# Hybrid SSM and conformer layer on 8 cores: the SSM input u made in three groups instead of two, with the SSM inputs and run steps at other places of the order

## The chip, the cores and the metric

The kernel runs on the 8 cores of one Trainium2 chip, one program on each, with nothing exchanged between them. Each core takes one prompt (2048 tokens and 16 meta tokens) and 16 of the 128 sampled sequences (8 tokens each). The time is device microseconds of the slowest core. The notes below name the engines as the profile does: PE (TensorE, matmuls; PEld is its weight loads), ACT (ScalarE), DVE (VectorE), POOL (GpSimd) and SP (SyncE, which mainly issues DMAs; so do ACT and POOL).

## The reference, cut to what matters

```python
def trunk_layer(x, h0_re, h0_im, conv_buf, p):
    proj = x @ p['w_in'] + p['b_in']
    u, cg = proj[..., :1024], proj[..., 1024:3072]
    gate_a, gate_b = sigmoid(proj[..., 3072:4096]), sigmoid(proj[..., 4096:])
    y, h_re, h_im = s5_scan(u, h0_re, h0_im, ...)       # 64 groups of 16 channels, a complex state of 64 each
    z = gelu(y)
    pa = (z * sigmoid(z @ p['w_glu'] + p['b_glu'])) @ p['w_a_out']
    glu = cg[..., :1024] * sigmoid(cg[..., 1024:])
    hist = concatenate([conv_buf, glu], axis=1)
    new_buf = hist[:, -30:]
    cv = silu(layer_norm(causal_depthwise_conv(hist, p['conv_w'], p['conv_b'])))   # width 31
    pb = cv @ p['w_b_out'] + p['b_b_out']
    mix = (gate_a * pa + gate_b * pb) @ p['w_o'] + p['b_o']
    x = layer_norm(ALPHA * x + mix)
    x = layer_norm(ALPHA * x + squared_relu_mlp(x))
    return x, h_re, h_im, new_buf
```

## The kernel before, in words

A core's 2192 rows are cut into five token tiles: four of 440 and one, tile 4, of 432, which holds the 128 sampled tokens. All of the order is written out by hand, in the same nested loops for each engine, and semaphores join them. A place in it is a pair such as ("G3", 5), the sixth step of tile 3's GLU. The stages, in order of time, are:

- entry LayerNorm, and **G0** to **G4**, the GLU of each tile: eight steps, each of two 8-matmul products (`dense_xb`) into two PSUM banks, a sigmoid on ACT and a product on DVE (`glu`), and a store of the result to HBM scratch (`gsc`; tile 4's sampled part to `sgsc`).
- **U0** and **U1**: u for a group of tiles (`u_chunk`). The state is spread over four shifts of the tokens, so its matmuls are 32 wide, four side by side in the array. U0 makes tiles 0 and 1 behind G1 in 16 chunks (two blocks of 32 channels, 220 columns each), U1 tiles 2, 3 and 4 behind G4 in 32 chunks (one block, 328 columns). Even chunks are evicted by ACT, odd ones by DVE. `us_store` writes u to `usc`.
- **C**: the convolution, 40 steps (8 channel blocks by 5 tiles). Its input is read back from `gsc` and `sgsc` by `x4_load`, 12 DMAs of 2.7 MB for a block, into one of two buffers. ACT evicts.
- then gate_b (GB), the conv's output product (BO), gate_a (GA), the SSM output (SO), and the rest, with the MLP last.

Across U0 to C runs the SSM's recurrence, tile by tile. `ssm_in(t, w)` makes a quarter of tile t's scan input XH: two banks of 32 small matmuls with a 1 MB weight tile `win(t, w)`, which is loaded from scratch for every quarter. Before ACT and DVE overwrite the quarter of XH, they wait until POOL has finished the scan of that half for tile t - 1 and copy it out. `run_step(t, h, l)`, l = 1 to 4, makes the recurrence inside runs of five steps, on DVE, for half h; then `scan_carry(t, h)` on POOL carries it over the runs. The table SSM_IN says at which place each quarter stands, RUN_STEP the same for the run steps.

The weight tiles `win` of tiles 0 and 1 lie in the buffers WB and WA and are issued by SP; those of tiles 2 to 4 lie in one buffer, S2 (a third of WSL). The first is issued by SP and each later one by ACT, once the matmuls of the quarter before are done (line 1560). S2 also holds the conv cache rows (CSO) until their 17 stores, `ncv_s` and `ncv_p`, have read it (lines 951 and 952). SP issues in program order, and so a wait there holds all that is behind it. The six PSUM banks are handed out in one fixed order (`bank_plan`), so PE runs at most six banks ahead of the evictions.

Of the kernel before, what the change touches and what calls it, by code (L numbers as in the profile page):

```python
# [252 lines left out]
def bank_plan():  # L253
# [43 lines left out]
    glu(3)  # L297
    glu(4)
    u(1)
# [37 lines left out]
def build():  # L337
# [307 lines left out]
    P_TR, P_U, P_GLU, P_SI, P_CV = sig("p_tr", 2), sig("p_u", 64), sig("p_glu"), sig("p_si"), sig("p_cv", 40)  # L645
# [4 lines left out]
    A_SQE, A_TR, A_U, A_SG, A_SI, A_CV = sig("a_sqe", 1), sig("a_tr", 1), sig("a_u", 32), sig("a_sg"), sig("a_si", 4), sig("a_cv", 40)  # L650
# [5 lines left out]
    D_VAR, D_XN, D_TR, D_U, D_GLU, D_SI = sig("d_var", 1), sig("d_xn", 1), sig("d_tr", 1), sig("d_u", 32), sig("d_glu"), sig("d_si", 4)  # L656
# [21 lines left out]
    ost_out = [dma(f"ost_out{i}") for i in range(6)]  # L678
# [3 lines left out]
    us_out = [dma("us_out0"), dma("us_out1")]  # L682
# [15 lines left out]
    def evacuated(key):  # L698
# [4 lines left out]
        if kind == "u":  # L703
            return (A_U, D_U)[i % 2].at(0, (16 * t + i) // 2)
# [20 lines left out]
    def ost(i):  # L725

        i = i % 6
# [40 lines left out]
    def sp_program():  # L768
# [41 lines left out]
        def win_load(t, w):  # L810
# [7 lines left out]
            elif (t, w) == (2, 0):  # L818
                load("s2", ("win", 2, 0), winsc[0], cv_out.last())
# [20 lines left out]
        def after_ssm_in(stage, k):  # L840
# [7 lines left out]
            if t < 2:  # L848
                win_load(t, w)
# [14 lines left out]
        def x4_load(c, part):  # L864
# [6 lines left out]
            elif c == 0 and part == 0:  # L871
                SP.wait_ge(*P_SI.at(1, 7))
# [88 lines left out]
        load("s1", ("cw", 1), cwsc[1], P_U.at(0, 47), AT["cw", 1])  # L961
# [1425 lines left out]
```

## Time and profile before

| | us |
|---|---|
| median of the three runs shown | 1628.21 |
| the three runs | 1541.91, 1665.45, 1628.21 |
| the profiled execution | 1536.16 |
| span of its slowest core (core 5) | 1535.1 |
| spans of all cores | 1509.6 to 1535.1 |
| PE busy | 1286.7 (84%) |
| DVE busy | 880.6 (57%) |
| ACT busy | 469.3 (31%) |
| POOL busy | 397.1 (26%) |

The busy shares are means over the whole span. The change touches the stretch from 230 to 480 us, so the rows further down are all of that stretch but for two that price a kind of instruction. In a row of the trace "<-" behind a bracket names what ended the idle time. Where a row groups several instructions, "x32" is their count and the second number the time from the first's start to the last's end.

### The profile page before, as it was taken

What the parts mean: (1) busy time and instruction counts of PE and PEld (TensorE: products, weight loads), DVE (VectorE), ACT (ScalarE), POOL (GpSimd) and SP (SyncE); (2) the same over time, 40 slices, a digit from 0 to 9 for tenths busy, and PEclk for the clock granted to TensorE, in tenths of its full rate; (3) what the DMA queues carried; (4) which work ended last, traced back from release to release, by engine and by line L of the source; (5) the groups of instructions that cost most, each with busy time, mean ns of one, the idle gap of its engine ahead of it and who ended that gap; (6) DMA issues with size and microseconds to landing.
All of it is one profiled execution on the core that took longest, in us unless ns stands there. A gap on an engine that the chain in (4) does not pass through costs nothing.

```text
span 1535.1 us, 30042 instructions; the slowest of 8 cores (1509.6 to 1535.1 us)
## 1 busy us (share of the span) xinstructions
PE 1286.7 (84%) x11094; PEld 703.3 (46%) x11094; DVE 880.6 (57%) x1646; ACT 469.3 (31%) x836; POOL 397.1 (26%) x607
## 2 busy tenths in 40 slices
PE   2768678867468789799779997898999999999995
PEld 1336445554244344455544544454445445444442
DVE  5674577646354988765125798776332332345875
ACT  2337233222123583156444001123004104203231
POOL 5349075737878800000000000000000000002333
PEclk8889999888789999899789999999999999999986
DMA  9735622398993320274872361002212103103111
GB/s 179 181 106 162 188 68 94 98 296 229 276 259 110 63 50 13 73 191 170 220 184 41 110 174 33 28 1 56 55 28 56 28 14 70 28 4 94 55 69 69
DMA packets 67196, 162.15 MB, mean 106 GB/s; under 512 B 15199, under 2 KB 40991, under 8 KB 58701
## 3 DMA queue, kind: packets, MB, share of 16 engines
q1 hardware_dynamic: 59277, 109.67, 23.2%
q0 software_dynamic: 5040, 36.93, 13.7%
q10 hardware_dynamic: 2736, 13.63, 2.7%
q8 instruction: 91, 1.49, 0.4%
q14 instruction: 52, 0.43, 0.1%
HBM read 159.86 MB, written 38.72 MB: 129 GB/s over the span
## 4 chain that ended last, share of the span: by engine, by line
PE 62%; DVE 14%; DMA 9%; issue 7%; ACT 5%; SPq 3%; DVEq 0%; POOL 0%; ACTq 0%; POOLq 0%
PE PS L1231 20%; PE PS L1249 16%; PE PS L1240 9%; PE PS L1430 4%; PE PS L1263 4%; DMA WSL<-winsc 3%; PE PS L1313 3%; DMA HJ<-hbsc 2%; DMA W<-wall 1%; PE PS L1288 1%; DVE R L2225 1%; SPq L836 1%; ACT CVN L1488 1%; ACT L1488 1%; SPq L876 1%
## 5 line engine op out<-in xcount | busy, mean ns | idle before, releaser
L1249 PE MATMUL PS<-WSL,H 128*128 128x512 bf16 x1088 | 248.0, 386 | 7.9 <-DVE H L2183 7.9
L1044 POOL DMA_DIRECT2D WSL<-wall x26 | 14.6, 564 | 792.6 <-PE PS L1249 314.6
L1488 ACT ACTIVATE H<-PS,VECS 128x432 bf16<-128x432 f32 (+1 forms) x160 | 99.1, 623 | 324.0 <-PE PS L1231 323.9
L1240 PE MATMUL PS<-XB,WSL 128*128 128x440 bf16 (+1 forms) x800 | 162.8, 360 | 35.5 <-ACT G L1488 10.6
L1249 PEld LDWEIGHTS PS<-WSL,H 128*128 128x128 bf16 x1088 | 107.5, 99 | 142.1 <-issue 30.5
L2257 DVE TENSOR_TENSOR R<-PS,R 128x512 f32<-128x512 f32 x136 | 94.0, 691 | 126.1 <-PE PS L1249 126.0
L2183 DVE TENSOR_TENSOR H<-H 128x432 bf16<-128x432 bf16 (+1 forms) x160 | 70.5, 447 | 137.1 <-ACT H L1488 136.7
L1231 PE MATMUL PS<-X,WSL 128*128 128x432 bf16 (+1 forms) x640 | 128.9, 365 | 5.6 <-DVE X L2239 5.6
L1240 PEld LDWEIGHTS PS<-XB,WSL 128*128 128x128 bf16 x800 | 77.6, 99 | 112.2 <-issue 46.7
L1231 PE MATMUL PS<-X,WS 128*128 128x432 bf16 (+1 forms) x640 | 122.1, 352 | 0.0
L1240 PE MATMUL PS<-XB,W 128*128 128x440 bf16 (+1 forms) x480 | 100.0, 361 | 5.7 <-DVE GL L1951 5.7
L1231 PEld LDWEIGHTS PS<-X,WSL 128*128 128x128 bf16 x640 | 64.9, 102 | 68.1 <-issue 15.4
L1231 PEld LDWEIGHTS PS<-X,WS 128*128 128x128 bf16 x640 | 63.3, 99 | 56.8
L1263 PE MATMUL PS<-XB,WSL 128*32 128x220 bf16 (+1 forms) x2048 | 69.9, 295 | 14.6 <-issue 14.2
L1313 PE MATMUL PS<-X,WSL 128*32 128x440 bf16 (+1 forms) x1280 | 70.6, 365 | 13.3 <-DMA X<-sgsc 11.7
L1231 PE MATMUL PS<-CVN,WSL 128*128 128x440 bf16 (+1 forms) x320 | 65.7, 366 | 10.7 <-DVE G L2144 7.8
L1240 PEld LDWEIGHTS PS<-XB,W 128*128 128x128 bf16 x480 | 47.6, 100 | 51.9 <-issue 14.7
L1263 PEld LDWEIGHTS PS<-XB,WSL 128*32 128x32 bf16 x2048 | 58.0, 102 | 23.9 <-issue 17.4
L1053 POOL TENSOR_TENSOR XH<-XH,SCR 128x160 f32<-128x160 f32 (+2 forms) x112 | 63.7, 569 | 16.3 <-POOL XH L1052 0.4
L1249 PE MATMUL PS<-WSL,MX 128*128 128x512 bf16 x272 | 64.3, 378 | 0.0
L1052 POOL TENSOR_TENSOR XH<-XH,SCR 128x160 f32<-128x160 f32 (+2 forms) x112 | 58.9, 526 | 16.1
L1430 PE MATMUL PS<-ZT,WSL 128*128 128x440 bf16 (+1 forms) x320 | 61.7, 353 | 0.8 <-ACT ZT L1487 0.8
(221 smaller groups left out, 1989.4 us busy)
## 6 DMA issues: line engine op xcount, KB each, us to landing
WSL<-wall POOLq DMA_DIRECT2D x26, 1024.0 KB, 9.6
WSL<-winsc ACTq DMA_DIRECT2D x11, 1024.0 KB, 10.2
X<-gsc SPq DMA_DIRECT2D x32, 303.0 KB, 6.9
XS<-xp SPq DMA_DIRECT2D x15, 512.0 KB, 8.6
R<-xp SPq DMA_DIRECT2D x15, 512.0 KB, 5.6
yp<-R SPq DMA_DIRECT2D x15, 512.0 KB, 2.6
X<-gsc SPq DMA_DIRECT2D x32, 220.0 KB, 6.8
WA<-winsc SPq DMA_DIRECT2D x5, 1024.0 KB, 6.1
```

The costliest lines, as they stand in the source:

```text
L836: SP.dma_start(out=H0S[:, 16 * h:16 * h + 16, ri, :], in_=src[:, q].rearrange("p (q s) -> p q s", s=NSEQ)).then_inc(*h0_in[h].inc())
L1052: step(POOL.tensor_tensor(out=x, in0=x, in1=m1, op=ALU.add))
L1053: step(POOL.tensor_tensor(out=x, in0=x, in1=m2[:, :, ::-1, :], op=ALU.add))
L1231: ins = MM(PS[:, b, 0:nt], lhsT=wm[:, kc, o4 * 128:(o4 + 1) * 128], rhs=rhs[:, kc, :], start=(kc == 0), stop=(kc == 7))
L1240: ins = MM(shifts(b, t), lhsT=wm[:, kc, o4 * 128:(o4 + 1) * 128], rhs=x[:, kc], start=(kc == 0), stop=(kc == 7))
L1249: ins = MM(PS[:, b, :], lhsT=cols(act, 128 * r, 128)[:, kc, :], rhs=wm[:, kc, :], start=(kc == 0 and bias is None), stop=(kc == 7))
L1263: ins = MM(PS[32 * s:32 * s + 32, b, qq * n:(qq + 1) * n], lhsT=wmat("in", q // 16)[:, kc, 32 * (q % 16):32 * (q % 16) + 32], rhs=view(XB, ...
L1313: ins = MM(PS[op, b, ns:nt], lhsT=lhsT, rhs=xv[:, jj, TOK0[t] + 4 * g:TOK0[t] + 4 * g + npr], start=(g == 0 and t < LAST), stop=(g == 7), ...
L1430: ins = MM(PS[:, b, 0:NT_OF[t]].rearrange("p (t k) -> p t k", t=TC), lhsT=wm[:, kc, 128 * (oc % 4):128 * (oc % 4) + 128], rhs=zt(t)[:, kc] ...
L1488: return ACT.activation(out=out, in_=in_, func=func, bias=bias, scale=scale)
L2183: TTm(out=h, in0=h, in1=h, op=ALU.mult).then_inc(*D_HD.inc(q, k))
L2257: TTm(out=half(r, h), in0=PS[:, BANK["f2", q, 2 * r + h], :], in1=half(r, h), op=ALU.add).then_inc(*D_F2.inc(q, 2 * r + h))
```

## The change

u is made in three groups: tiles 0 and 1 as before; tiles 2 and 3 in the same form (16 chunks of two blocks, 220 columns) between G3 and G4; tile 4 alone behind G4, in 8 chunks of four blocks with 108 columns. The SSM inputs and run steps of tiles 1 to 4 get new places. The weight tiles of tile 2 move to the buffer WA and are issued by SP. `usc` stores of tiles 2 and 3 go ahead of G4. To make room, GLUS (tile 4's sampled GLU) moves in memory and its load waits for the last weight transposes; one output buffer of the state store falls away. Cut to its core:

```diff
-U_TILES = [(0, 1), (2, 3, 4)]
-U_PER = [2, 1]
-U_CHUNKS = [16, 32]
+U_TILES = [(0, 1), (2, 3), (4,)]
+U_PER = [2, 2, 4]
+U_CHUNKS = [16, 16, 8]
+U_BASE = [0, 16, 32]
+U_GROUP = [0, 0, 1, 1, 2]
...
-SSM_IN |= {("G3", 2): (1, 0), ("G3", 4): (1, 1), ("G4", 2): (1, 2), ("G4", 4): (1, 3)}
-SSM_IN |= {("U1", 16): (2, 0), ("U1", 18): (2, 1), ("U1", 26): (2, 2), ("C", 0): (2, 3)}
-SSM_IN |= {("C", 5): (3, 0), ("C", 7): (3, 1), ("C", 14): (3, 2), ("C", 16): (3, 3)}
-SSM_IN |= {("C", 23): (4, 0), ("C", 25): (4, 1), ("C", 32): (4, 2), ("C", 34): (4, 3)}
+SSM_IN |= {("G3", 1): (1, 0), ("G3", 3): (1, 1), ("U1", 1): (1, 2), ("U1", 3): (1, 3)}
+SSM_IN |= {("U1", 11): (2, 0), ("U1", 13): (2, 1), ("G4", 4): (2, 2), ("G4", 6): (2, 3)}
+SSM_IN |= {("U2", 4): (3, 0), ("U2", 6): (3, 1), ("C", 7): (3, 2), ("C", 9): (3, 3)}
+SSM_IN |= {("C", 17): (4, 0), ("C", 19): (4, 1), ("C", 27): (4, 2), ("C", 29): (4, 3)}
...
+RUN_STEP |= {("G3", 3 + l): (1, 0, l) for l in range(1, 5)}
+RUN_STEP |= {("U1", 4 + l): (1, 1, l) for l in range(1, 5)}
+RUN_STEP |= {("U1", 14): (2, 0, 1), ("U1", 15): (2, 0, 2), ("G4", 0): (2, 0, 3), ("G4", 1): (2, 0, 4)}
+RUN_STEP |= {("G4", 7): (2, 1, 1), ("U2", 0): (2, 1, 2), ("U2", 1): (2, 1, 3), ("U2", 2): (2, 1, 4)}
+RUN_STEP |= {("U2", 7): (3, 0, 1), ("C", 0): (3, 0, 2), ("C", 1): (3, 0, 3), ("C", 2): (3, 0, 4)}
...
     glu(3)
+    u(1)
     glu(4)
-    u(1)
+    u(2)
...
+    K.sb("PAD1", [128, 2 * 7040], mybir.dt.uint8)
     GLUS = K.sb("GLUS", [128, NCH, NSEQ, SROW], BF16)
-    K.sb("PAD1", [128, 21120 - 9984], mybir.dt.uint8)
...
-        PLACE["win", 2, w] = PLACE["win", 3, w] = PLACE["win", 4, w] = S2
+        PLACE["win", 2, w], PLACE["win", 3, w], PLACE["win", 4, w] = WA[:], S2, S2
...
-        i = i % 6
+        i = i % 5
...
             elif c == 0 and part == 0:
-                SP.wait_ge(*P_SI.at(1, 7))
+                SP.wait_ge(*P_SI.at(2, 7))
...
-        for i in range(32):
+        for i in range(8):
             if i > 0:
-                after_ssm_in("U1", i - 1)
+                after_ssm_in("U2", i - 1)
             if i == 2:
...
-                win_load(2, 0)
-            if i == 16:
-                load("s0", ("cw", 0), cwsc[0], P_U.at(0, 16 + 15), AT["cw", 0])
-                for t in (2, 3, 4):
-                    us_store(t, 0)
-            if i in (6, 18):
-                x4_load(i // 18, 0)
-                x4_load(i // 18, 1)
+                x4_load(0, 0)
+                x4_load(0, 1)
+                win_load(3, 0)
+            if i == 5:
+                load("s0", ("cw", 0), cwsc[0], P_U.at(0, U_BASE[2] + 3), AT["cw", 0])
+                us_store(4, 0)
+                x4_load(1, 0)
+                x4_load(1, 1)
...
         POOL.wait_ge(*A_PADB.at(0, 15))
+        POOL.wait_ge(*P_PB.at(0, 15))
         POOL.dma_start(out=GLUS[:], in_=sconv_fm.rearrange("p (k s r) -> p k s r", k=NCH, s=NSEQ)).then_inc(*hist_in.inc())
```

On SP, from the stores of the conv cache to the first conv weights. ncv_s and ncv_p are those stores, WSL<-winsc is the weight tile in S2, X<-gsc and X<-sgsc the conv input of a block, WSL<-cwsc the conv weights. Before:

```order
L951 DMA ncv_s<-WSL 8x1024 x16
L952 DMA ncv_p<-WSL 30x1024
L783 DMA WSL<-winsc 128x4096
L876 DMA X<-gsc 32x4x880 x4
L876 DMA X<-gsc 32x4x1212
...
L879 DMA X<-sgsc 32x4x621
L783 DMA WSL<-cwsc 128x4096
```

and now:

```order
L963 DMA ncv_s<-WSL 8x1024 x16
L964 DMA ncv_p<-WSL 30x1024
L879 DMA X<-gsc 32x4x880 x4
L879 DMA X<-gsc 32x4x1212
...
L882 DMA X<-sgsc 32x4x621
L786 DMA WSL<-winsc 128x4096
L786 DMA WSL<-cwsc 128x4096
```

The weight tile has moved behind the 12 loads of conv block 0.

On PE, from the last cache transposes to the convolutions. The 32x328 and 32x108 matmuls are u chunks, the 128x55 ones the SSM inputs (32 for a quarter), 32x440 the convolution. Before:

```order
L1263 MATMUL PS<-XB,WSL 32x328 x480
L1288 MATMUL PS<-US,WSL 128x55 x32
L1263 MATMUL PS<-XB,WSL 32x328 x64
L1288 MATMUL PS<-US,WSL 128x55 x32
L1263 MATMUL PS<-XB,WSL 32x328 x256
L1288 MATMUL PS<-US,WSL 128x55 x32
L1263 MATMUL PS<-XB,WSL 32x328 x160
L1313 MATMUL PS<-X,WSL 32x440 x32
```

and now:

```order
L1275 MATMUL PS<-XB,WSL 32x108 x384
L1297 MATMUL PS<-US,WSL 128x55 x32
L1275 MATMUL PS<-XB,WSL 32x108 x256
L1297 MATMUL PS<-US,WSL 128x55 x32
L1275 MATMUL PS<-XB,WSL 32x108 x128
L1322 MATMUL PS<-X,WSL 32x440 x128
```

Before, 15 chunks stood ahead of the first SSM input with a weight tile in S2; now three do behind the transposes, five in all.

## Rows read from the trace of the kernel before

**Rows 1.** Timeline of PE: start us, us, line, operation, count, idle before

```profile
254.43 1.63 PE L1240 MATMUL PS<-XB,WSL 128*128 128x432 bf16 x8
...
285.64 1.30 PE L1263 MATMUL PS<-XB,WSL 128*32 128x328 bf16 x32
...
296.74 16.92 PE L1263 MATMUL PS<-XB,WSL 128*32 128x328 bf16 x480
...
327.20 1.65 PE L1288 MATMUL PS<-US,WSL 128*128 128x55 bf16 x32 [8.86 <-DMA WSL<-winsc]
...
350.86 1.65 PE L1313 MATMUL PS<-X,WSL 128*32 128x440 bf16 x32
...
449.18 1.60 PE L1288 MATMUL PS<-US,WSL 128*128 128x54 bf16 x32 [13.81 <-DMA WSL<-winsc]
...
472.64 1.60 PE L1288 MATMUL PS<-US,WSL 128*128 128x54 bf16 x32 [3.63 <-DMA WSL<-winsc]
...
483.00 7.61 PE L1240 MATMUL PS<-XB,WSL 128*128 128x440 bf16 x40
```

**Rows 2.** Waits, 126 to 520: us in total, times, longest

```profile
PE PS L1288 <- DMA WSL<-winsc: 43.0, 6, 13.8
...
PE PS L1313 <- DMA X<-sgsc: 11.7, 2, 11.5
```

**Rows 3.** One window: busy us by engine, PEclk, DMA share, GB/s

```profile
351.00:483.00 132.00, 81.67 (x1829) 51.71 (x1817) 64.61 (x96) 34.10 (x57) 104.99 (x210) 0.82 0.85 239
```

**Rows 4.** Timeline of POOL: scan carries

```profile
266.46 0.47 POOL L1050 TENSOR_TENSOR SCR<-HCAR,ARP 128x160 f32<-128x160 f32 x1 [13.83 <-DVE XH L1988]
...
294.08 0.24 POOL L1088 COPY HCAR<-XH 128x32 f32<-128x32 f32 x1
...
347.10 0.47 POOL L1050 TENSOR_TENSOR SCR<-HCAR,ARP 128x160 f32<-128x160 f32 x1 [21.34 <-DVE XH L1988]
```

**Rows 5.** Timeline of DVE: GLU products and a run step between

```profile
257.84 0.68 DVE L1951 SCALAR_TENSOR_TENSOR GL<-PS,VECS,SG 128x440 bf16<-128x440 f32 x1 [0.24 <-DVE XH L1988]
...
262.02 0.35 DVE L1948 SCALAR_TENSOR_TENSOR GNEW<-PS,VECS,SG 128x128 bf16<-128x128 f32 x1 [0.31 <-DVE XH L1988]
...
290.96 0.52 DVE L1951 SCALAR_TENSOR_TENSOR GL<-PS,VECS,SG 128x304 bf16<-128x304 f32 x1
```

**Rows 6.** Timeline of ACT: the first eviction of U1

```profile
293.94 0.69 ACT L1488 ACTIVATE US<-PS,VECS 128x220 bf16<-128x220 f32 x2 [7.46 <-DMA sgsc<-GLUS]
```

**Rows 7.** Timeline of SP's DMA queue: issues behind G4

```profile
298.51 7.62 SPq L951 DMA_DIRECT2D ncv_s<-WSL  x16
...
309.18 0.35 SPq L783 DMA_DIRECT2D WSL<-winsc  x1
...
309.69 3.27 SPq L876 DMA_DIRECT2D X<-gsc  x5
...
317.54 0.61 SPq L879 DMA_DIRECT2D X<-sgsc  x1
```

**Rows 8.** Timeline of PE: small matmuls (220 columns; 224 beside 32)

```profile
171.12 3.23 PE L1263 MATMUL PS<-XB,WSL 128*32 128x220 bf16 x127 [3.39 <-issue]
...
631.53 0.38 PE L1222 MATMUL PS<-CSE,BBP 128*32 128x224 bf16 x4
...
633.03 0.37 PE L1222 MATMUL PS<-CSE,BBP 128*32 128x224 bf16 x4
```

**Rows 9.** DMA totals of 309 to 469, issues with us to landing, then 425 to 450

```profile
DMA packets 27689, 43.48 MB, mean 272 GB/s; under 512 B 10187, under 2 KB 20920, under 8 KB 25778
...
WSL<-winsc ACTq DMA_DIRECT2D x11, 1024.0 KB, 10.2
...
WSL<-winsc SPq DMA_DIRECT2D x1, 1024.0 KB, 5.2
...
WSL<-wall POOLq DMA_DIRECT2D x1, 1024.0 KB, 17.5
...
DMA packets 2670, 5.90 MB, mean 236 GB/s; under 512 B 281, under 2 KB 1659, under 8 KB 2407
```

More of the change, by code:

```diff
@@ L227 @@
+RUN_STEP |= {("U2", 7): (3, 0, 1), ("C", 0): (3, 0, 2), ("C", 1): (3, 0, 3), ("C", 2): (3, 0, 4)}
+RUN_STEP |= {("C", 10 + l): (3, 1, l) for l in range(1, 5)}
+RUN_STEP |= {("C", 20 + l): (4, 0, l) for l in range(1, 5)}
+RUN_STEP |= {("C", 30 + l): (4, 1, l) for l in range(1, 5)}
 PRE_C_READY = {("BO", 15): 0, ("BO", 19): 1}
@@ L677, in build @@
     y_out = dma("y_out")
-    ost_out = [dma(f"ost_out{i}") for i in range(6)]
+    ost_out = [dma(f"ost_out{i}") for i in range(5)]
     xh_in = [dma(f"xh_in{sl}") for sl in range(3)]
@@ L681, in build @@
     c_w = {n: dma("c_" + n) for n in ("s0", "s1", "s2", "s3", "w3", "w4", "w5")}
-    us_out = [dma("us_out0"), dma("us_out1")]
+    us_out = [dma(f"us_out{g}") for g in range(3)]
     gl_out = [dma(f"gl_out{i}") for i in range(8)]
@@ L800, in us_store @@
             n = 16 * NHMAX
-            g = 0 if t < 2 else 1
-            last = 16 * g + U_CHUNKS[g] // 2 * (half + 1) - 1
+            g = U_GROUP[t]
+            last = U_BASE[g] + U_CHUNKS[g] // 2 * (half + 1) - 1
             SP.wait_ge(*A_U.at(0, last // 2))
@@ L817, in win_load @@
                 load("wa", ("win", 0, 3), winsc[3], AT["wt", 6], AT["wt", 7])
-            elif (t, w) == (2, 0):
-                load("s2", ("win", 2, 0), winsc[0], cv_out.last())
+            elif (t, w) == (3, 0):
+                load("s2", ("win", 3, 0), winsc[0], cv_out.last())
             else:
@@ L943, in sp_program @@
                 us_store(1, 1)
-        for i in range(32):
+            if t == 3:
+                for i in range(16):
+                    if i > 0:
+                        after_ssm_in("U1", i - 1)
+                    if i == 10:
+                        us_store(2, 0)
+                        us_store(3, 0)
+                us_store(2, 1)
+                us_store(3, 1)
+        for i in range(8):
             if i > 0:
-                after_ssm_in("U1", i - 1)
+                after_ssm_in("U2", i - 1)
             if i == 2:
@@ L1018, in sp_program @@
                 row_load(BC4, 4, "b_o", P_SS.at(0, 9))
-                row_load(BC2, 2, "ln1_g", *(AT["ost", i] for i in range(4, 10)))
+                row_load(BC2, 2, "ln1_g", *(AT["ost", i] for i in range(5, 10)))
                 row_load(BC3, 3, "ln1_b", D_SST.at(0, 9))
@@ L1379, in pe_program @@
                     ssm_in("U0", i)
-        for i in range(U_CHUNKS[1]):
-            u_chunk(1, i)
+            if t == 3:
+                for i in range(U_CHUNKS[1]):
+                    u_chunk(1, i)
+                    ssm_in("U1", i)
+        for i in range(U_CHUNKS[2]):
+            u_chunk(2, i)
             if i < 2:
@@ L1634, in act_program @@
                     ssm_in("U0", i)
-        for i in range(U_CHUNKS[1]):
-            u_chunk(1, i)
+            if t == 3:
+                for i in range(U_CHUNKS[1]):
+                    u_chunk(1, i)
+                    ssm_in("U1", i)
+        for i in range(U_CHUNKS[2]):
+            u_chunk(2, i)
             if i < 2:
@@ L1654, in act_program @@
                 ACT.wait_ge(*P_SI.at(LAST, 7))
-                for t_ in U_TILES[1]:
+                for t_ in range(2, NTI):
                     ACT.wait_ge(*AT["us", t_])
@@ L2039, in conv_ln @@
                         DVE.wait_ge(*P_SI.at(LAST, 7))
-                        for t_ in U_TILES[1]:
+                        for t_ in range(2, NTI):
                             DVE.wait_ge(*AT["us", t_])
@@ L2131, in dve_program @@
                     run_step("U0", i)
-        for i in range(U_CHUNKS[1]):
-            u_chunk(1, i)
-            ssm_in("U1", i)
-            run_step("U1", i)
+            if t == 3:
+                for i in range(U_CHUNKS[1]):
+                    u_chunk(1, i)
+                    ssm_in("U1", i)
+                    run_step("U1", i)
+        for i in range(U_CHUNKS[2]):
+            u_chunk(2, i)
+            ssm_in("U2", i)
+            run_step("U2", i)
         for k in range(40):
```

80 lines of the change are left out of this document (34 added, 46 removed).

## The prediction

> **What bounds the kernel now.** I read the PE timeline first, then who waited for whom, then POOL's and SP's timelines and the DMA totals. In the PE timeline [rows 1] the reader should see five marks: tile 4's GLU begins at 254.43 us, the second group of u at 285.64, the convolutions at 350.86, and the next stage (the gate_b projection) at 483.00; between 327 and 473 stand long idle gaps, nearly all ended by a DMA. The waits view [rows 2] sums them: PE waited 43.0 us in six waits for `winsc` tiles (the SSM input weights) and 11.7 for the conv input X. The window row [rows 3] says the same of the conv stage: 132 us, of which PE is busy 81.67, at a granted clock of 0.82, DMA share 0.85. So this stage is bound by transfers. After 483.00 every stage starts from the last conv output (the LayerNorm needs all eight channel blocks), and nothing behind it is edited but one output buffer less; so the change is worth what it moves that mark, and I sum it there.
>
> POOL carries the scan [rows 4]. One half scan takes 266.46 to 294.32, 27.9 us, and POOL sat idle 13.83 us before one and 21.34 before another, for a DVE run step each time. These are the breaks that the new placement is aimed at. POOL's idleness costs PE only where ACT and DVE stand at an SSM input for it, so closing them is no gain by itself.
>
> **What is removed, added, moved.**
>
> *Matmuls of u.* Removed: 32 chunks of 32 matmuls with 328 columns. 480 of them took 16.92 us [rows 1], 35.3 ns each, 36.1 us for 1024. Added: 16 chunks of 64 matmuls with 220 columns; 127 such took 3.23 us [rows 8], 25.4 ns, 26.0 us for 1024; and 8 chunks of 128 matmuls with 108 columns, a shape that no row has. By columns alone 108 would be a third of 328, 11.9 us for 1024. The nearest small ones are four of 32 columns alternating with four of 224: from 631.53 to 633.03, seven such groups of eight, 27 ns each [rows 8], although by columns (256 per group against the 328 that take 4 x 35.3) they would need about 14. So a small matmul seems to cost 25 ns or more whatever its columns. I take 27: 27.6 us, 3.45 a chunk; ends 11.9 and 36. PE's work grows 17.5 us, but I will show that all of it but one chunk lies under waits. Evictions stay 64 for both groups (32x2 before, 16x2 + 8x4 now): nothing.
>
> *Tile 3's GLU to the end of the new u1.* DVE is what is late here: a GLU step with a run step takes 257.84 to 262.02, 4.2 us [rows 5], against 3.1 for PE. Placing tile 1's first input and run steps one step earlier starts its scan at about 262.5 instead of 266.46 (one step). It ends at 290.4. Tile 1's second half is ready by 287 and scans 290.5 to 318.4; there is no break. Tile 2's first input (u1, chunk 11) must wait for the 290.4, and its run steps (3.45 each, with their u and GLU evictions) end near 312, so its scan runs 318.4 to 346.3. No break either: POOL is ahead of before, where this one began at 347.10 [rows 4]. So here the change does what it says.
>
> *Tile 4's GLU.* It used to begin at 254.43. Now 26 us of u1 and the carry stand before it, and it begins near 295. In its fifth step tile 2's third quarter is evicted; ACT and DVE stand there until the scan of tile 1 ends, 318.4. Then three more GLU steps, each with sigmoid, product and one input eviction, about 3.8 us: the last product lands at 330, where before it was at 290.96 [rows 5]. That is 39 us later, and what hangs on it is all the conv input. From there the path is as before: ACT could evict the first u of the last group only after the `sgsc` stores, 293.94 [rows 6], and SP began the cache stores 7.5 us after the product [rows 7]: now 338.5. Its 17 stores take 8.1 (298.51 to about 306.6), so the 12 loads of conv channel block 0 start at 347 instead of 309.69.
>
> *The queue order on SP.* Before, `win(2,0)` went out right behind those stores at 309.18, ahead of the 12 loads; now its heir `win(3,0)` stands behind them. They took 309.69 to 318.15, 8.5 us [rows 7]. So it is issued at 355.5 and, with 2.7 MB before it on the same rings, lands after 5.2 (the SP load of before) to 10.2 (the median on ACT's queue) [rows 9]; I take 8.5: 364. PE has finished u2's first five chunks by then (five times 3.45 plus 3.6 for the transposes, from 327: 348) and stands 16 us. The 16.92 us of cover that the 15 old chunks gave to `win(2,0)` are gone. Then the input (1.6), the load of `win(3,1)`, 10.2, which covers two chunks, the input, one chunk of 3.45: convolutions start at 381, against 350.86: **+30**. At that mark the new order has both quarters of tile 3's first half done that before were still to come, and one of tile 2: three inputs fewer remain.
>
> *The conv stage.* 132 us [rows 3] contain five `winsc` waits (43.0 less the 8.86 at 327.20 [rows 1, 2], so 34.1) and one of 11.5 for X [rows 2]. Remaining now: `win(3,3)`, `win(4,1)`, `win(4,3)`, each with two convs (3.2 us) between its issue and its use. The pairs of before waited from 3.63 [rows 1] to 13.81 (that one beside POOL's cast). I take 7.7, 10 and 5; the X wait I take at 8, since the H0S loads with their small packets stay in front of it, but four of the six `usc` stores and two weight loads are out of its way. Together 31 instead of 45.6: -15. Three inputs less: -4. Fewer restarts at half clock: -2. POOL is no bound: tile 3's scan starts at 394 after its run steps (a new break of 20 us, for POOL finished tile 2 at 374), the later ones at 422, 451 and 482, and each input comes within 2 us of its scan. 132 - 21 = 111; the stage ends at 492, **+9**.
>
> *Late next, and costed at nothing:* POOL's last scan ends near 530 (before, 534) and its weight casts with it; their readers come later. The `usc` and `hbsc` stores that move ahead of tile 4's GLU lie ahead of the crowded stretch. The extra POOL wait before the GLUS load is 3 us and its reader 130 us away. Five output buffers for six: a wait for a store twenty conv-like chunks old. If the cover of any failed it would be one landing, 2 to 10 us.
>
> **Sum.** 1536.16 us of the profiled execution + 9 = **1545**. That execution is 92 us under the median of the three runs shown, 1628.21, and close to the lowest, 1541.91; the same program spreads that far. Bounds: `win(3,0)` at 5.2 or 17 (-3, +9: the cast that landed after 17.5 [rows 9]), the last GLU product 326 to 336 (-4, +6), conv waits 17 to 45 (-14, +14), the chunk price (0, +5). The likeliest case's own range is 1520 to 1568.
>
> **Rivals.**
> *A, the design pays (faster).* If the conv waits fall to their least (three of 3.63, none for X), the stage lasts 132 - 35 - 6 = 91, to 472; if tile 4's GLU also comes 8 us earlier, 464: 1517. For it: 43.48 MB went in 309 to 469 [rows 9]; less four weight loads of 1.05, four `usc` and one `hbsc` store of 0.45 it is 37. Against: these loads wait for the stream that starts 37 us later. It passes 2% only with both and no wait for `win(3,0)`: convs from 363 with nothing but PE's own 81.67 and the unnamed 4.6 [rows 3] end at 449, 1502.
> *B, the stream is the bound (slower than before).* From 309.69 the transfers ran almost without a pause to 469, at 272 GB/s. 37 MB from 347 at that rate end at 483, and the last convs 14 us behind, 497: +14, 1550. But where a cast ran beside them the rate fell to 236 (425:450) [rows 9], and the stream is tied to conv progress by two buffers. At 236 it lasts 157: 504 + 14 = 518, +35, 1571. It decides below about 240. For it: the idle stretch until 347 can't be made up. Against: with fewer parties in the queues the rate should rise.
> *C, the carry is faster than I think.* If PE's runahead hides half of the stand at 318.4, the last product is at 320 and all follows: 482, 1535.
> *D, a page's rule.* If a megabyte load took little over 4 us once the queue is thin, waits behind two convs would be 1 us each: 20 less in the three of the conv stage, 6 less before it, 1519. The mechanism here is that 8 loads meet only X; the rows have 5.2 once and 10.2 as the median of eleven, in a saturated queue that stays. The Trainium skill ("DMA: Bandwidth & Descriptors", Anatomy of one DMA) fits a transfer by 2.0 us plus bytes over 436e9, for 1 MB 4.4; here the median disagrees.
>
> **Numbers.** Forecast 0.60, A 0.12, B 0.15, C 0.08, D 0.05. A change of 2%, 31 us, is what a measurement of this kernel tells from none: faster is under 1505.4, slower over 1566.9. Faster 0.12 (A's far end, with what the walk could miss), slower 0.15 (B's far end and the forecast's), same 0.73. The range starts at 1515, which leaves out A's far end, and would end at 1571; but a median of runs of this unchanged program is shown 92 us above its profile, and 1545 + 92 = 1637 must be held too, so it ends at 1645.
>
> **What would show it.** Right: POOL with no break longer than 2 us between about 262 and 374, then one of 15 to 25 us; the last GLU product near 330; a PE wait of over 10 us for WSL<-winsc before u2's sixth chunk; convs from about 381 to 492; 108-column matmuls at 25 to 28 ns. Wrong: convs that start before 365; a conv stage under 100 us (A) or over 130 (B); 108-column matmuls at 12 or 80 ns; or later stages that move by more than a few us against the 483 mark.

## The result and the profile after

The changed kernel takes 1547.78 us (median of 8 runs, 1544.28 to 1552.57), the kernel before on the same chip 1541.2 (median of 8, 1531.81 to 1680.79). The ratio of the two is **1.0069, with a 95% interval of 1.0048 to 1.009**: slower by 0.7%, some 10 us. (Single runs of either kernel can lie 100 us higher; the ratio leaves those out, which is why it isn't that of the medians.) Run again on two other chips, beside the experiments, the same kernel gave 1.0086 (1.0061 to 1.0112) and 1.0069 (1.0053 to 1.0085).

The slowest core is core 4 now and was core 5, and the spans of the cores differ by up to 26 us. So the marks are compared as means over the eight cores of each profiled run ("last GLU product" is its start, "stage lasts" the time from the first convolution to the end of the last):

| us, mean of 8 cores | before | after | moved | forecast (core 5) |
|---|---|---|---|---|
| last GLU product of tile 4 | 293.9 | 327.6 | +33.7 | +39 |
| convolutions start | 355.1 | 379.3 | +24.2 | +30 |
| conv stage lasts | 129.4 | 113.6 | -15.8 | -21 |
| convolutions end | 484.5 | 492.9 | +8.4 | +9 |
| gate_a ends | 724.0 | 731.7 | +7.7 | carried on |
| span | 1527.6 | 1535.4 | +7.8 | +9 |

Now the rows. The timeline of PE after the change answers to [rows 1] and [rows 8]: start us, us, line and operation, count, and in brackets the idle time before, with what ended it.

```profile
276.27 8.71 PE L1275 MATMUL PS<-XB,WSL 128*32 128x220 bf16 x290 [2.50 <-issue]
...
295.47 1.64 PE L1252 MATMUL PS<-XB,WSL 128*128 128x432 bf16 x8
...
325.80 1.70 PE L1275 MATMUL PS<-XB,WSL 128*32 128x108 bf16 x128
...
333.84 1.70 PE L1275 MATMUL PS<-XB,WSL 128*32 128x108 bf16 x127 [0.62 <-issue]
337.71 2.54 PE L1275 MATMUL PS<-XB,WSL 128*32 128x108 bf16 x128 [2.17 <-issue]
341.31 1.98 PE L1275 MATMUL PS<-XB,WSL 128*32 128x108 bf16 x77 [1.06 <-issue]
359.49 1.65 PE L1297 MATMUL PS<-US,WSL 128*128 128x55 bf16 x32 [16.20 <-DMA WSL<-winsc]
361.07 2.43 PE L1275 MATMUL PS<-XB,WSL 128*32 128x108 bf16 x143
369.76 2.77 PE L1275 MATMUL PS<-XB,WSL 128*32 128x108 bf16 x113 [6.26 <-issue]
...
381.13 4.09 PE L1322 MATMUL PS<-X,WSL 128*32 128x440 bf16 x84
...
419.64 6.62 PE L1322 MATMUL PS<-X,WSL 128*32 128x440 bf16 x96 [10.23 <-DMA X<-sgsc]
...
447.73 1.60 PE L1297 MATMUL PS<-US,WSL 128*128 128x54 bf16 x32 [9.15 <-DMA WSL<-winsc]
```

On this core tile 4's GLU begins at 295.47, the weight tile `win(3,0)` is waited for 16.20 us, and convolutions start at 381.13: the forecast had 295, 16 and 381. A chunk of 108 columns takes 1.70 us, 13.3 ns a matmul, where 27 had been taken. And a wait stands in these rows that no part of the forecast speaks of: `issue`, idle time of PE for which the profile shows nothing that it waited for, again and again after 127 or 128 matmuls.

The timeline of SP's DMA queue (line, transfer, count), which answers to [rows 7], and POOL's timeline, to [rows 4]:

```profile
334.11 5.44 SPq L963 DMA_DIRECT2D ncv_s<-WSL  x16
...
340.07 3.27 SPq L879 DMA_DIRECT2D X<-gsc  x5
...
349.12 1.21 SPq L786 DMA_DIRECT2D WSL<-winsc  x1
```

```profile
262.02 0.46 POOL L1061 TENSOR_TENSOR SCR<-HCAR,ARP 128x160 f32<-128x160 f32 x1 [7.90 <-DVE XH L2005]
...
289.63 0.46 POOL L1061 TENSOR_TENSOR SCR<-HCAR,ARP 128x160 f32<-128x160 f32 x1
...
317.45 0.47 POOL L1061 TENSOR_TENSOR SCR<-HCAR,ARP 128x160 f32<-128x160 f32 x1
...
344.99 0.46 POOL L1061 TENSOR_TENSOR SCR<-HCAR,ARP 128x160 f32<-128x160 f32 x1
...
396.15 0.47 POOL L1061 TENSOR_TENSOR SCR<-HCAR,ARP 128x160 f32<-128x160 f32 x1 [23.45 <-DVE XH L2005]
```

The design does what it says on POOL: four half scans in a row from 262.02, with no break. The time did not fall with it, and none of the long waits of PE before the change, neither those for weight tiles nor those for X [rows 2], was for POOL. The waits of 126 to 520 us in total, count and longest, answer to [rows 2], and the window of the conv stage of this core to [rows 3] (us, busy time of PE, PEld, DVE, ACT, POOL with counts, granted clock, DMA share, GB/s):

```profile
PE PS L1297 <- DMA WSL<-winsc: 37.0, 5, 16.2
...
PE PS L1322 <- DMA X<-sgsc: 14.2, 3, 10.2
```

```profile
381.00:499.00 118.00, 77.93 (x1742) 48.73 (x1731) 50.24 (x80) 31.00 (x52) 71.72 (x148) 0.86 0.85 237
```

One weight wait fewer and PE busy 4 us less (three inputs fewer): the stage shrank from 132 to 118 us from slowest core to slowest core, at the same rate of transfer, 237 GB/s for 239 [rows 3].

### The profile page after: what moved, and what is told of

Read it like the earlier page. It is cut to its first block, busy times and chain, and to the rows that moved or that the text cites. A ratio compares the mean times of both kernels' runs of the same rounds, so it can differ in the third digit from the quotient of the medians.

```text
span 1543.2 us, 32041 instructions; the slowest of 8 cores (1522.8 to 1543.2 us)
## 1 busy us (share of the span) xinstructions
PE 1279.4 (83%) x12084; PEld 711.5 (46%) x12118; DVE 880.9 (57%) x1646; ACT 467.6 (30%) x836; POOL 392.8 (25%) x607
## 4 chain that ended last, share of the span: by engine, by line
PE 57%; DVE 15%; DMA 10%; issue 8%; ACT 5%; SPq 4%; DVEq 1%; POOL 0%; ACTq 0%; POOLq 0%
PE PS L1243 19%; PE PS L1261 16%; PE PS L1252 7%; PE PS L1443 4%; PE PS L1275 3%; DMA WSL<-winsc 2%; DMA HJ<-hbsc 2%; PE PS L1322 2%; DMA X<-sgsc 2%; SPq L879 2%; DMA WA<-winsc 1%; DMA W<-wall 1%; ACT L1501 1%; DVE R L2247 1%; PE PS L1297 1%
## 5 line engine op out<-in xcount | busy, mean ns | idle before, releaser
L1261 PE MATMUL PS<-WSL,H 128*128 128x512 bf16 x1062 | 240.4, 381 | 11.7 <-DVE H L2205 10.6
L1243 PE MATMUL PS<-X,WSL 128*128 128x432 bf16 (+1 forms) x640 | 123.1, 354 | 5.6 <-DVE X L2261 5.6
L1275 PE MATMUL PS<-XB,WSL 128*32 128x220 bf16 (+1 forms) x3072 | 78.2, 267 | 27.1 <-issue 25.2
L1322 PE MATMUL PS<-X,WSL 128*32 128x440 bf16 (+1 forms) x1280 | 70.8, 366 | 20.3 <-DMA X<-sgsc 14.2
L1275 PEld LDWEIGHTS PS<-XB,WSL 128*32 128x32 bf16 x3072 | 70.2, 109 | 33.0 <-issue 31.0
L1063 POOL TENSOR_TENSOR XH<-XH,SCR 128x160 f32<-128x160 f32 (+2 forms) x112 | 58.8, 525 | 16.4 <-POOL SCR L1062 0.4
```

Of the source, the lines that this page charges most:

```text
L1063: step(POOL.tensor_tensor(out=x, in0=x, in1=m1, op=ALU.add))
L1243: ins = MM(PS[:, b, 0:nt], lhsT=wm[:, kc, o4 * 128:(o4 + 1) * 128], rhs=rhs[:, kc, :], start=(kc == 0), stop=(kc == 7))
L1261: ins = MM(PS[:, b, :], lhsT=cols(act, 128 * r, 128)[:, kc, :], rhs=wm[:, kc, :], start=(kc == 0 and bias is None), stop=(kc == 7))
L1275: ins = MM(PS[32 * s:32 * s + 32, b, qq * n:(qq + 1) * n], lhsT=wmat("in", q // 16)[:, kc, 32 * (q % 16):32 * (q % 16) + 32], rhs=view(XB, ...
L1322: ins = MM(PS[op, b, ns:nt], lhsT=lhsT, rhs=xv[:, jj, TOK0[t] + 4 * g:TOK0[t] + 4 * g + npr], start=(g == 0 and t < LAST), stop=(g == 7), ...
```

## The experiments

Each ratio is to the kernel before on the same chip, and "start", "end" and "issue" are means of eight cores: the convolutions' start and end, and the waits of the u matmuls on issue between 250 and 390 us. Before has 355.1, 484.5 and 1.8; after 379.3, 492.9 and 13.3. The changed kernel itself, profiled three times, twice on further chips, has starts that differ by 4 us and ends by 7. The variants `e1_swap`, `e2_late`, `e3_space`, `e4_h0` and `e12_few` to `e15_bspace` ran without it beside them, and so a mark of theirs says something only beyond such a spread.

### Is the loss real?

The changed kernel, unedited, on two more chips.

> The changed kernel once more, so that the variants beside it have it on the same chip. Theory T (the late GLU of tile 4 starts the transfers of the conv stage late; the stage then runs shorter since fewer weight tiles are left in it, and 8 us stay over): last GLU product 327.6, convolutions 379 to 493, ratio to the kernel before 1.005 to 1.009. Rival N (the loss of 0.7 per cent is the chip's or the session's, not the change's): a ratio between 0.998 and 1.003.

> The changed kernel once more, beside the two that follow. Theory S: last GLU product 328, convolutions 379 to 498, issue waits of the u matmuls 13 to 14 us, ratio 1.006 to 1.010. Rival N: below 1.004.

Ratios 1.0086 and 1.0069, starts 382.8 and 378.5, ends 498.0 and 490.6, issue 14.1 and 14.9. Rival N is out. The end of 498.0 is 5 us later than expected.

### The transfers: where conv block 0's loads and the weight tile stand

The weight tile ahead of the 12 loads (`e1_swap`), or the 12 loads ahead of the cache stores (`e7_x4e`):

```diff
+                win_load(3, 0)
                 x4_load(0, 0)
                 x4_load(0, 1)
-                win_load(3, 0)
```

> The changed kernel with one edit on SP: the weight tile of tile 3's first quarter is issued ahead of the 12 loads of conv block 0, as its counterpart was before the change. Theory S (the conv stage begins late for its start conditions): the 16.2 us wait for this tile falls to about 6, convolutions start 8 to 10 us earlier and the end moves -5 to -9 us. Theory T (the stream of transfers from the first conv load on is the bound): the stage begins earlier but its end stays, 0 to -2 us, and the waits inside the conv stage grow by what the first one lost.

```diff
+        for c in range(8):
+            SP.wait_ge(*AT["gl", LAST, c])
+        x4_load(0, 0)
+        x4_load(0, 1)
...
-                x4_load(0, 0)
-                x4_load(0, 1)
                 win_load(3, 0)
```

> The changed kernel with the 12 loads of conv block 0 issued right behind tile 4's GLU stores, ahead of the 17 cache stores, and the weight tile of tile 3 right behind those. Theory T: the loads start at about 331 for 340 and the weight tile goes out at about 345 for 349; PE's wait for it falls from 16 to 12, convolutions start near 375 and end near 487, ratio 1.003 to 1.005. Rival I (the loads share the rings with the stores, so the stream only changes its order): convolutions start at 379 and end at 491 or later, ratio 1.006 or more.

With the swap PE's wait for the weight tile falls to 5.93 us, in the timeline of the slowest core:

```profile
353.94 1.65 PE L1297 MATMUL PS<-US,WSL 128*128 128x55 bf16 x32 [5.93 <-DMA WSL<-winsc]
```

The start comes 9 us earlier, at 370.5, and the stage lasts 2 us longer (115.9): the end is 486.4, 6.5 earlier, within what theory S expected and not theory T. Timed it is 1.0053 (1.0027 to 1.008), whose interval still holds the change's own 1.0069. The second edit starts at 376.6 and ends at 489.7, ratio 1.0061 (1.0039 to 1.0082): theory T's side by the marks, rival I's by the ratio. So this queue order accounts for some of the loss at most. The swap confirms the term of the sum (PE's 16 us) and shows that the stage takes back only little of what the start gains.

### The carry ahead of tile 4's last steps

Tile 2's last two quarters two steps later, so that ACT and DVE have less to wait for within tile 4's GLU:

```diff
-SSM_IN |= {... ("G4", 4): (2, 2), ("G4", 6): (2, 3)}
+SSM_IN |= {... ("G4", 6): (2, 2), ("U2", 0): (2, 3)}
-RUN_STEP |= {("G4", 7): (2, 1, 1), ("U2", 0): (2, 1, 2), ...}
+RUN_STEP |= {("U2", l): (2, 1, l) for l in range(1, 5)}
```

> The changed kernel with tile 2's third and fourth quarters placed at G4 step 6 and U2 chunk 0 instead of G4 steps 4 and 6, run steps one place later. Theory C (tile 4's GLU is late because ACT and DVE stand in it for the scan of tile 1): the stand vanishes, the last GLU product and with it the first conv load come 3 to 6 us earlier, the end -2 to -5. Rival P (it is late for PE's 26 us of u work alone): product and end within 1 us.

The last product came at 325.5 for 327.6 (the changed kernel itself has 326.5 to 328.9 in its three profiles), the convolutions started at 382.0 and ended at 495.0, ratio 1.0076 (1.005 to 1.0102). So theory C's 3 to 6 us are missed, and rival P's "within 1 us" holds within that spread: the stand at the scan's end, for which ACT waited 4.08 us until 317.58 in the changed kernel, costs some 2 us at most.

### The conv stage: spaced inputs, and the H0S loads elsewhere

Inputs of tiles 3 and 4 five convolutions apart for two (`e3_space`), and the small-packet H0S loads moved to tile 2's GLU (`e4_h0`):

```diff
-... ("C", 7): (3, 2), ("C", 9): (3, 3)}
-SSM_IN |= {("C", 17): (4, 0), ("C", 19): (4, 1), ("C", 27): (4, 2), ("C", 29): (4, 3)}
+... ("C", 5): (3, 2), ("C", 10): (3, 3)}
+SSM_IN |= {("C", 16): (4, 0), ("C", 21): (4, 1), ("C", 27): (4, 2), ("C", 32): (4, 3)}
```

> The changed kernel with the pairs of SSM inputs in the conv stage five convolutions apart instead of two (C 5 and 10, 16 and 21, 27 and 32), so that a weight tile has 7.8 us of convolutions to land behind. Theory S: the three waits of 3.4, 9.2 and 7.2 us fall to 5 in sum, end -8 to -14 us. Theory T: the waits move to the conv input X, end 0 to -3 us. The scan on POOL ends about 5 us later and costs nothing under both.

```diff
+            if t == 2:
+                SP.wait_ge(*P_SI.at(0, 5))
+                h0_load(0)
+                h0_load(1)
...
-            if k == 3:
-                h0_load(0)
-                h0_load(1)
```

> The changed kernel with the four loads of the initial state H0 (8192 pieces of 64 bytes) issued at tile 2's GLU instead of the fourth convolution. Theory T: the stream loses some 12 us of work, and the end moves -8 to -12 us. Theory S: the 10.2 us wait for the conv input of block 2 goes, end -6 to -10 us; if its place is taken by the weight tiles that follow, 0 to -3 us. What it costs at tile 2's GLU, where the queues are half empty, 0 to 1 us.

Spacing takes the stage's weight waits from 16.4 us to 0.7, and the waits for X rise from 11.0 to 21.6: stage 109.7 for 113.6, ratio 1.0056 (1.0031 to 1.0081). The waits of its slowest core from 380 to 490:

```profile
PE PS L1322 <- DMA X<-sgsc: 23.6, 3, 13.5
...
PE PS L1297 <- DMA WSL<-winsc: 5.2, 1, 5.2
```

The H0S move takes the waits for X from 11.0 to 3.4 and the stage to 104.7, the shortest of all; but tile 4's GLU came 5 us later (333.0), the end is 488.7, and the ratio is 1.0062 (1.0036 to 1.0087). Within the stage nothing took that wait's place (weight waits 15.4 us); what it gained was lost ahead of it. Only the spacing shows a wait that comes back under another name, by two thirds. The transfers show what left the stage with the H0S loads: from 380 to 490 us the changed kernel moved 22050 packets at 255 GB/s, this one 14980 at 276.

### Grouping without the new order

u of tiles 2 and 3 behind tile 4's GLU again, with the old places of the inputs; groups and buffers stay. The core of the edit:

```diff
-    u(1)
     glu(4)
+    u(1)
     u(2)
```

> The changed kernel with u of tiles 2 and 3 made behind tile 4's GLU again, and the SSM inputs and run steps of tiles 1, 3 and 4 where the kernel before has them; three groups, the 108-column matmuls and the new places in memory stay. Theory T: the loss is the order, that is tile 4's GLU behind u1. Its last product returns to 294, convolutions start at 355 to 359 (the u matmuls cost 3.5 us more than before: 26.0 and 13.6 against 36.1) and end at 485 to 489, ratio 1.000 to 1.003. Rival G (the grouping costs it: the small matmuls and their evictions, or the weight tile issued by SP): the product returns to 294, but the convolutions end at 491 or later, ratio 1.005 or more.

**Theory T fell.** Ratio 1.0148 (1.0107 to 1.0189), nearly twice the loss of the change on the same chip (1.0086). The product was back at 289.9, but convolutions started at 375.3 and ended at 500.8. Rival G's numbers hold, but by far more than evictions or the weight tile would give: issue is 23.6 us, and on the slowest core the waits for `WSL<-winsc` before the convolutions are 6.2 us. PE's timeline of the slowest core behind tile 4's GLU:

```profile
308.52 3.19 PE L1278 MATMUL PS<-XB,WSL 128*32 128x220 bf16 x127 [0.97 <-issue]
...
339.54 4.88 PE L1278 MATMUL PS<-XB,WSL 128*32 128x220 bf16 x127 [2.80 <-issue]
...
354.57 3.06 PE L1278 MATMUL PS<-XB,WSL 128*32 128x108 bf16 x128 [3.44 <-issue]
...
366.68 2.17 PE L1278 MATMUL PS<-XB,WSL 128*32 128x108 bf16 x128 [2.54 <-issue]
```

This gave a new theory S: PE's instructions are themselves loaded by DMA, in blocks, and in this stretch the blocks are late. The DMA totals have a queue for them. Of the whole execution before, and of after:

```profile
q8 instruction: 91, 1.49, 0.4%
```

```profile
q8 instruction: 99, 1.62, 0.4%
```

Packets, MB, share. A packet is 16.4 KB, and the 8 more are what the grouping adds: 1024 matmuls and as many weight loads, 256 instructions to a packet. That fits the pauses after 127 or 128 matmuls. No view here gives the time of a single packet, so that a block is late is inferred from the counts and from the edits below.

### Instructions alone

The kernel before, with each 328-column matmul of U1 split in two. Same order, same columns, twice the instructions.

```diff
+                        for lo, hi in ((0, 220), (220, n)) if g == 1 else ((0, n),):
-                        ins = MM(PS[32 * s:32 * s + 32, b, qq * n:(qq + 1) * n],
+                            ins = MM(PS[32 * s:32 * s + 32, b, qq * n + lo:qq * n + hi],
```

> The kernel before with each 328-column matmul of u's second group split in two, of 220 and 108 columns: same places, same columns, twice the matmuls and weight loads (2048 of each for 1024). Theory S (PE's instructions come by DMA in blocks, and in the full stretch the blocks arrive late, so u's price there is by instructions): the waits of the u matmuls on their own issue rise from 1.8 us (mean of the cores, 250 to 390) to 20 or more, convolutions start at 365 to 375 for 355, ratio 1.006 to 1.014. Rival L (the previous variant lost by the places of tile 2's inputs, or by what was laid out anew): the chunks hide under the wait for the weight tile, convolutions start at 355 to 358, ratio 1.000 to 1.003.

Ratio **1.0134** (1.0099 to 1.0169). Issue 27.4 us for 1.8, start 380.3 for 355.1, and everything behind is carried on: stage 128.6 for 129.4, end 509.0, span +25.5. Rival L is out. The waits of the slowest core from 250 to 390, of this kernel and then of before:

```profile
PE PS L1264 <- issue: 29.4, 13, 5.3
...
PE PS L1289 <- DMA WSL<-winsc: 2.1, 1, 2.1
```

```profile
PE PS L1288 <- DMA WSL<-winsc: 17.9, 3, 8.9
...
PE PS L1263 <- issue: 1.6, 1, 1.6
```

The idle time that stood at the weight tile is gone too: PE now arrives after it. The stretch from the last GLU product to the first convolution of the same two cores, before and then this kernel:

```profile
291.00:350.86 59.86, 45.32 (x1104) 36.56 (x1108) 31.98 (x63) 16.29 (x42) 28.32 (x59) 0.87 0.73 228
```

```profile
297.30:384.80 87.50, 55.01 (x2098) 49.98 (x2102) 32.19 (x63) 16.02 (x42) 30.58 (x62) 0.80 0.53 158
```

It is 27.6 us longer: 17.9 us are idle time (27.8 more on issue, less what no longer stands at the weight tile and elsewhere), and 9.7 are PE's busy time for the same columns. Of these the smaller pieces account for some 3.5 us (an estimate: 25.4 and 13.3 ns for a pair where 35.3 stood); for the rest the granted clock, 0.80 for 0.87, is at hand, but no run isolates it.

### How the two share the loss

A quarter of tile 4's u matmuls, or half of their columns, in the changed kernel (both leave part of tile 4's u out):

```diff
-            for kc in range(8):
+            for kc in (0, 7) if g == 2 else range(8):
```

> The changed kernel with a quarter of tile 4's u matmuls (two of the eight input blocks, so u of tile 4 is incomplete: 256 matmuls for 1024). Theory S: the u matmuls' waits on issue fall from 13.3 us to 4 or less; convolutions then start when the second weight tile of tile 3 has landed and its input is made, at 374 to 376 for 379, ratio 1.004 to 1.006. Rival W (those waits only stand in for the wait on the weight tile): issue falls, the weight waits of the stretch rise by as much, and convolutions start at 378 or later.

```diff
-... b, qq * n:(qq + 1) * n], ... [(1, n)] ...
+... b, qq * n:qq * n + m], ... [(1, m)] ...     # m = 54 if g == 2 else n
```

> The changed kernel with 54 of the 108 columns in tile 4's u matmuls (half of its u isn't made), as many instructions as before. Theory S: the runs of 128 matmuls get shorter (0.9 to 1.6 us for 1.7), but the waits on issue grow by what they save: 14 to 18 us for 13.3, convolutions start at 378 to 380. Rival K (the price is by columns): issue stays at 13 or falls, convolutions start 2 to 3 us earlier, at 376 to 377.

Fewer instructions: issue 4.5, start 378.0, ratio 1.0057 (1.0028 to 1.0087). The GLU product came later on that chip (331.0); from it to the start it is 47.0 us for 51.7. Fewer columns: issue rises to 16.4, from the product to the start 52.9, ratio 1.0076 (1.0044 to 1.0109). Both starts (378.0 and 384.5) are from a chip on which the changed kernel itself wasn't run. Halving the columns saves no time, so here the price does not go by columns; and with a quarter of the matmuls the start is no earlier than 378, as rival W has it: most of the issue waits lie beside the wait for the weight tile.

Then the number of u matmuls in the last groups cut to the 1024 of before (640 and 384), in the new order and in the old (u of tiles 2 to 4 is incomplete in both):

```diff
-            for kc in range(8):
+            for kc in {0: range(8), 1: (0, 1, 2, 3, 7), 2: (0, 1, 7)}[g]:
```

> The changed kernel with as many u matmuls in its last two groups as the kernel before has (five of eight input blocks for tiles 2 and 3, three of eight for tile 4: 640 and 384, 1024 together; u of these tiles is incomplete). Theory S (two costs that cover one another: the instructions, 2 us here, and the late GLU of tile 4, the rest): tile 4's GLU comes 4 to 8 us earlier, at 320 to 324, since 10 us of PE's work ahead of it are gone but DVE paces it; issue waits fall to 5 or less; convolutions start at 369 to 373, ratio 1.001 to 1.004. Rival O (the order costs nothing by itself, the instructions are all): ratio 0.997 to 1.001. Rival D (the product does not move, DVE and the scan's end set it): ratio 1.005 to 1.007.

> The variant with u of tiles 2 and 3 behind tile 4's GLU (groups and new buffers kept, old places of the inputs) with the same cut: 640 and 384 matmuls for 1024 each. Theory S (its loss of 21 us was the instructions): issue waits fall from 23.6 us to 5 or less, convolutions start at 350 to 357 for 375, ratio 0.998 to 1.003. Rival L (its loss was partly the places of tile 2's inputs or the buffers): convolutions start at 362 or later, ratio 1.006 or more.

| ratio to before | 1024 matmuls | 2048 matmuls |
|---|---|---|
| old order, new groups | 1.0006 (0.9994 to 1.0018) | 1.0148 (1.0107 to 1.0189) |
| new order, new groups | 1.0045 (1.003 to 1.006) | 1.0069 (1.0053 to 1.0085) |

All values but the 1.0148 are from one chip. The new order alone costs 0.4%, 6 us: its product comes at 325.0 even so (320 to 324 expected), and convolutions start at 373.4. The 1024 further matmuls cost 1.4% in the old order. The cut is no clean count of instructions, for it also takes out some 18 us of PE's own work (384 matmuls of 25.4 ns and 640 of 13.3), so that both kernels on the left have 15 us less of it than the kernel before; only the split above holds the columns. **Together they cost 0.7%, less than the sum.** In the new order 1024 of the 2048 run ahead of tile 4's GLU with 4.1 us of issue waits, and many of the others beside a wait that is there anyway. One part of the expectation missed: the old order with the cut still has issue waits of 12.6 us, for 5 expected, most of them at its narrow chunks. The same chunks have none in the new order with the cut, and why is open. They lie within the cover, and the start is 351.5.

### A version that beats both

The H0S loads at tile 2's GLU in the kernel *before*, and the same with spaced inputs ((3,0) to (4,3) at convolutions 4, 8, 13, 17, 22, 26, 30, 35).

> The kernel before with the two H0S loads (small packets) issued at tile 2's GLU and not behind conv block 0's loads. Theory T: what hangs in the conv stage on X falls from 11 us to 3 or 4, as in the same edit of the changed kernel; tile 4's GLU comes up to 5 us later, 299 for 294, which moves the loads of conv block 0 by as much, so the conv stage ends within 482 to 486, ratio 0.998 to 1.002. Rival H (those loads are only in the way at the end of a full stream, and the wait is taken over by the weight tiles): X falls and the weight waits rise from 29 to 35, end 486 or later, ratio 1.002 to 1.005. Rival F (the GLU has slack, nothing comes late): end 478, ratio 0.995.

> The kernel before with the H0S loads at tile 2's GLU and the SSM inputs of tiles 3 and 4 four or five convolutions apart for two. Theory T (each weight wait has the stream or two convolutions behind it): the weight waits of the conv stage fall from 25.6 to 12 or less, half of it comes back as waits for X (from 3.5), the stage takes 112 to 117 us for 122 and ends at 465 to 469, ratio 0.988 to 0.992. Rival B (the stream sets the stage, whatever waits for it): the stage takes 120 or more, ratio 0.994 to 0.997.

The first takes 0.995 (0.993 to 0.9971) of the kernel before: waits for X 3.5 us for 11.2, start 351.8, stage 122.1 for 129.4, end 474. Rival F hits the ratio, with an end 4 us earlier than it had. Here the GLU isn't late (291.1). Spacing on top brings nothing (0.9966, 0.9942 to 0.999): weight waits fall from 25.6 to 10.5, but the waits for X rise from 3.5 to 8.4 and the stage takes 123.8 us, so theory T fell and rival B hit. PE also waits for the copies that ACT makes behind each scan, which it does without the spacing too (4.6 us there, 8.3 here). The waits of its slowest core, 352 to 476:

```profile
PE PS L1314 <- DMA X<-sgsc: 7.8, 1, 7.8
PE PS L1289 <- ACT XH L1488: 4.7, 2, 3.8
PE PS L1314 <- ACT XH L1488: 3.6, 1, 3.6
```

A second buffer for the weight tiles wasn't tried.

## Why the prediction was right and wrong

The time lay in the range, and the sum's +9 us is within 2 us of the measured loss (0.69%, 10.6 us). Yet **what was called likeliest, no difference that can be told, was wrong**: the kernel is slower by more than its measurement is uncertain. And the sum came so close in part by luck: in the mean of the cores the start moved +24 for +30 and the stage -16 for -21, two misses that cancel.

- **The step that failed** is the one under "Numbers" that turned the sum into chances: "a change of 2%, 31 us, is what a measurement of this kernel tells from none", and the range up to 1645 for a median 92 us above its profile. The working gave +9; it should have been stated as a small loss. Eight runs on each side gave an interval of 0.4% in width, and the 92 us of spread never entered the comparison. The sign of the sum was right and was thrown away.
- **"Matmuls of u"** is the term of the sum that failed, in both directions. First the price: a 108-column matmul takes 13.3 ns, not 27, nearly what the columns give. The row that it was taken from [rows 8] lay in a stretch at half clock. The same group of matmuls stands 81 us later on the same core: seven groups of eight from 712.14 to 712.99, 15.2 ns each, where 631.53 to 633.03 gave 27. The windows around both in the kernel before (the granted clock is the third number from the end, 0.50 and 1.00) and two of the later rows:

```profile
631.00:633.10 2.10, 1.60 (x64) 1.51 (x64) 2.10 (x5) 0.00 (x0) 0.00 (x0) 0.50 0.65 257
712.00:713.20 1.20, 1.20 (x66) 0.98 (x65) 0.00 (x0) 0.63 (x1) 0.00 (x0) 1.00 0.89 280
```

```profile
712.14 0.27 PE L1222 MATMUL PS<-CSE,BBP 128*32 128x224 bf16 x4
...
712.99 0.27 PE L1222 MATMUL PS<-CSE,BBP 128*32 128x224 bf16 x4
```

  Then what was left out: "all of it but one chunk lies under waits" priced engine time only. The 1024 matmuls and 1024 weight loads more are 8 instruction blocks. In the split, where the wait at the weight tile covered only part of them, they cost 20 us (1.34% of 1535); here some 4 us come with them (1.0069 less 1.0045, 0.24%; the two intervals overlap, and the cut kernel has 18 us less of engine time as well). In the changed kernel the two errors nearly cancel: 14 us of engine time priced too dear (27.6 us for 1024, 13.6 measured) and 11.5 us of issue waits (13.3 for 1.8) not priced. The sign was in the row used for the price, [rows 8]: x127 behind 3.39 us of issue. It was read for its 25.4 ns and not for its bracket. The view that [rows 2] comes from has it too, as the second largest wait of PE from 126 to 520 us, and the prediction sums only the first and the third:

```profile
PE PS L1263 <- issue: 14.2, 6, 5.2
```

- **"Tile 3's GLU to the end of the new u1"**: right. Scans from 262.02, 289.63, 317.45, 344.99, against 262.5, 290.5, 318.4 and 346.3.
- **"Tile 4's GLU"**: product at 327.69 for 330. Cache stores from 334.11 for 338.5, conv loads from 340.07 for 347: 16 stores took 5.4 us where 7.6 had been read [rows 7].
- **"The queue order on SP"**: weight tile out at 349.12 for 355.5, used at 359.49 for 364, PE's stand 16.2 for 16. The start of 381.13 met 381 by two errors that cancel: 4.5 us earlier there, and then issue waits of 6.26, 1.82 and 1.21 between the weight tile and the convolutions, against chunks priced 1.7 us too dear.
- **"The conv stage"**: -15.8 for -21 in the mean. On core 4 it took 118 us for 111 and ended at 499 for 492: weight waits 3.36, 9.15 and 7.19 for 7.7, 10 and 5, X 14.2 for 8, and 6.2 of issue that no term has. POOL's break before tile 3's scan was 23.45 for 20. Its weight cast waited 15.5 us for PE, so the scan came at 439.76 for 422, a step not seen; none of PE's waits in the stage names POOL.
- **Rivals.** A (design pays) fell: four scans without a break, and the time rose. B: its nearer end, 497, is what the slowest core shows (499), while the mean of the cores moved +8.4 as the forecast had it; spacing speaks for the stream as the bound, but the rate in the stage was 237 GB/s for 239 before, and the 1571 end didn't come. C: the product came at 327.69, not 320, and later quarters gave 2 us at most. D: the weight waits behind two convolutions were 3 to 9 us, not 1; the fit that it names is for transfers that POOL issues, and these were issued by ACT.
- The Trainium skill ("Runtime: NRT & Kernel Launch", Instruction fetch mechanics) says that instructions are refilled in blocks of 16 KiB, 256 instructions, by a DMA queue of the engine's own, and that the cost of crossing a block is mostly hidden. The first half agrees with the rows (16.4 KB a packet, pauses after 127 or 128 matmuls with their weight loads). "Mostly hidden" holds for the wide matmuls of the kernel before (1.8 us of issue in its second group) and not for the others: in the split kernel 8 blocks more cost 20 us of time, some 2.6 each.

What stays open: how much of the late blocks is the load on the queues and how much the speed at which narrow matmuls use a block up; why the H0S loads delay tile 4's GLU by 5 us in the changed kernel and not in the one before, and what of the order's 6 us is the late conv input and what the weight tile behind it (the swap's 6.5 us in the profile are 0.16% in the timed runs, within the interval).

## What to carry to other kernels

Count instructions, not only engine time, when matmuls are cut narrower: PE's own program has to arrive too, and in the split each further block of 256 instructions had a price of about 2.6 us. Narrow matmuls did least harm in the stretch with little DMA traffic, or beside a wait. When transfers bound a stage, move what they queue behind (here the small-packet loads, -0.5% in the kernel before); a wait taken away in the stage itself can come back under another name. Before a row prices an instruction, read the granted clock around it, and its bracket. And when a sum gives a small loss with its sign clear, forecast a small loss; the spread of single runs doesn't say what a comparison can tell.

## What was unexpected of the hardware

- Of 128x32 matmuls, four side by side, one with 108 columns takes 13.3 ns (1.70 us for 128), with 220 columns 25 ns, with 328 columns 35.3.
- PE's waits on issue differ by stretch and by width. The 1024 matmuls of 220 columns have 4.1 us of them ahead of tile 4's GLU (mean of the cores; DMA share 0.37 on core 4) and about twice that behind it (`e11_behind`; share 0.89 from 310 to 345 us on core 7). But narrow ones pause for 1.4 to 3.4 us also at a share of 0.36 (345 to 375 us, same core), so a full queue isn't the whole of it.
- In the split kernel PE needed 9.7 us more of busy time for the same columns, at a granted clock of 0.80 for 0.87.
- Halving the columns of a chunk in the full stretch raised them (13.3 to 16.4 us) and saved no time.
